# Expert weights in halves, a scatter moved ahead, and row norms between two parts of the modulation, in a two-layer hybrid block with a routed mixture of experts

## The chip, the cores and the metric

The kernel runs on one core of a Trainium2 chip. The metric is the device time of one execution in microseconds. TensorE is called PE, its weight loads PEld, VectorE DVE, ScalarE ACT and SyncE SP. SP issues nearly all DMAs.

## The reference

All data are float32: 256 tokens of width 1024, two layers, batch 1.

```python
sc = silu(c)
for l in range(2):
    mod = sc @ ada_w[l] + ada_b[l]                  # 1024 -> 6 x 1024
    sh1, sc1, g1, sh2, sc2, g2 = split(mod, 6)
    h = rmsnorm(x, norm1_g[l]) * (1 + sc1) + sh1
    p = h @ w_in[l]                                 # 1024 -> 2328
    y = concat(rmsnorm(rglru(p)), rmsnorm(nsa(p)), rmsnorm(conformer_conv(p)))
    x = x + g1 * (y @ w_out[l])
    h2 = rmsnorm(x, norm2_g[l]) * (1 + sc2) + sh2
    x = x + g2 * hier_moe(h2)
return rmsnorm(x, final_norm_g)
```

`rglru` is a gated linear recurrence over 256 channels, `nsa` an attention of 8 heads of 64 with compressed, selected and windowed keys, `conformer_conv` a gated depthwise convolution of 31 taps over 256 channels. `hier_moe` has 4 groups of 4 experts. A token takes the best group and in it the best 2 experts; for each expert `hid = silu(t @ w_gate) * (t @ w_up)` of width 512, weighted, times `w_down`. Each of the three matrices of an expert is 1024 x 512 or 512 x 1024 floats, 2 MB.

## The kernel before

**Ring and stream.** All large weights pass through a ring of six slots in SBUF, each of 128 partitions by 4096 floats (2 MB). SP loads them in one written order: for a layer its head (`HEADS`: in layer 0 `ada0` to `ada3`, then `conv`, `ada4`, `q`, `ada5`, `kv`, `win`, `lru`, `cmpk`, `cmpv`, more `ada` parts, in layer 0 the first four parts of the next layer's modulation, and `out0`, `out1`), then `ITEMS`, the expert weights. Item number c goes to slot c % 6. A load waits until PE has used the item six places before it (`used`), and PE waits for a load with `arrived`, on the slot's semaphore `loaded`. An `ada` item is a column piece of 512 of `ada_w`; `modulation` multiplies it on PE with silu(c), ScalarE copies the bank into `acc`, and `mod_cols` turns part of it into columns by transposes that VectorE reduces into `cols` and, with parameters from `param`, into `amul`.

**Start.** SP issues c, `ada0`, `ada1`, the constants, x, `ada2`, `ada3`, the parameters of layer 0, the positions, the parameters of layer 1, `conv`, and so on. `modulation` of parts 0 and 1 runs over `ada0` to `ada3`; ScalarE then takes the squares and roots of the rows of x (`row_roots`), VectorE scales the rows into `xn` (`normalize_rows`) and reduces the modulation's columns. `rows_to_hT` transposes `xn` on PE into four banks, two channel blocks k each; ScalarE (banks 0 and 2) and VectorE (banks 1 and 3) write them as `hT` with shift and scale. `rows_to_hT` on PE ends by waiting for banks 2 and 3. The first user of `hT` in a layer is the projection `conv` (`proj_ch`), the user after the second norm the router's logits (L818).

**Experts.** The 16 experts go two at a time through eight passes (`NPAIR`). The 128 rows of a pass are four quads of 32 tokens; `tiles(i)` says which quad belongs to which of the two experts (a pair is 2+2 quads in passes 0 and 5 to 7, 3+1 in passes 1 to 4). Which experts form a pair is known only after the counts are ranked: SP waits for `order` ahead of pass 1 and reads the two numbers into registers. A pass on PE is

```python
up(l, i, "g")
if i:
    scatter(l, i - 1)
selection(l, i)
up(l, i, "u")
gather_rows(l, i + 1); transpose(l, i); gather_columns(l, i + 1)
down(l, i)
```

`up` is 8 contraction steps k of four matmuls of 32 rows by 512 columns; `down` is four steps j into each of two banks h. The six items of a pass are `g0 g1 u0 u1 d0 d1`, item e holding the whole matrix of expert e, and a stage needs both. `scatter` adds the result of the pass before back into x; its operand `ysp` is made by VectorE (`result`), ScalarE (`result_hi`) and VectorE (`result_lo`) from the banks of `down`. Ahead of pass 7, PE, ACT, DVE and SP each read a flag and branch over a fallback for overfull experts (`dense_pass`), which these inputs don't take.

**Banks.** Three PSUM banks belong to ScalarE's jobs and three to VectorE's, in turn; a job on PE waits until the job three before it is drained.

Of the kernel before, what the change touches and what calls it, by code (L numbers as in the profile page):

```python
# [147 lines left out]
class Waits:  # L148
# [10 lines left out]
    def now(self, name):  # L159
# [10 lines left out]
        "o_free", "att_ss", "att_root", "att_n", "y_ready", "lg_ready", "we_ready", "lg_exp", "oh_ready", "order", "sel_ready", "down_done", "ys_ready", "ysh_ready", "ysl_ready",  # L170
# [17 lines left out]
def place(l, name):  # L188

    c = BEFORE[l] + (HEADS[l].index(name) if name in HEADS[l] else len(HEADS[l]) + ITEMS.index(name))  # L190
    return c % NSLOT, c // NSLOT


def build(nc, d, out):
# [4 lines left out]
    with ctx:  # L199
# [165 lines left out]
        def _(pe):  # L365
# [3 lines left out]
            def proj_ch(b, l, name, c0, tiles, at=0):  # L369
# [19 lines left out]
            def arrived(l, name):  # L389
                s, before = place(l, name)  # L390
                pe.wait_ge(loaded[s], 16 * (before + 1))
# [52 lines left out]
            def rows_to_hT(l, norm):  # L444
# [9 lines left out]
                wait_drained("hT", l, norm, 2)  # L454
                wait_drained("hT", l, norm, 3)
# [105 lines left out]
            def weights(l, i, kind):  # L561

                for e in range(2):
                    arrived(l, kind + str(2 * i + e))
                return [slot_of(l, kind + str(2 * i + e)) for e in tiles(i)]

            def up(l, i, kind):

                w = weights(l, i, kind)
# [9 lines left out]
                for e in range(2):  # L579
                    used[l, kind + str(2 * i + e)] = written[kind, l, i]  # L580
# [9 lines left out]
            def down(l, i):  # L590

                w = weights(l, i, "d")
                wait_drained("hidT", l, i)
                for h in range(2):
                    for j in range(FH // P):
                        for c in range(4):
                            o = c * QUAD
                            last = mm(opsum[h][o:o + QUAD, :], hidT[i % 2][:, j * P + o:j * P + o + QUAD],  # L598
# [1233 lines left out]
```

## Time and profile before

| | us |
|---|---|
| median of 3 runs | 928.25 (926.13 to 932.75) |
| the profiled execution | 927.58, of which span 925.8 |
| PE busy | 825.3 (89%) |
| DVE busy | 391.3 (42%) |
| ACT busy | 232.7 (25%) |
| L576 matmuls (g and u) | 232.9 in 2048 |
| L598 matmuls (down) | 114.9 in 1024 |
| DMA | 293.52 MB, mean 317 GB/s |

A busy share is over the whole span and mixes stages. The profile also cuts the span into 40 slices of 23.1 us; layer 0's expert passes lie in slices 11 to 20 and layer 1's in slices 30 to 39, counted from 0.

### The profile page before, as it was taken

The numbers are of one execution on the slowest core, as the hardware profiler recorded it, in microseconds if no ns is written. First come the engines' busy times: TensorE is split into PE (matmuls) and PEld (weight loads), VectorE is DVE, ScalarE is ACT, GpSimd is POOL, SyncE is SP. The second block draws the span as 40 slices with busy tenths as digits, with TensorE's granted clock in tenths as the row PEclk, the third lists the DMA queues.
The fourth block names the chain that finished last, engine by engine and source line by source line (L and its number), as shares of the span: only waits on it lengthen the run. The fifth ranks groups of instructions, "written<-read, shape, count | busy, mean of one in ns | idle before, by whom it ended". The sixth has DMA issues, their size and how long they took to land.

```text
span 925.8 us, 13833 instructions
## 1 busy us (share of the span) xinstructions
PE 825.3 (89%) x5680; PEld 435.7 (47%) x5680; DVE 391.3 (42%) x1005; ACT 232.7 (25%) x521; POOL 0.5 (0%) x5
## 2 busy tenths in 40 slices
PE   2599999998899999989879999889799999988985
PEld 0278864554433443434337786455344344333422
DVE  0159366735623232322233846673653233232223
ACT  1241066414211110111031117640411111111103
POOL 0000000000000000000000000000000000000000
PEclk8589999999899999999999999989989999999998
DMA  8998549954199999999994755950419999999971
GB/s 333 390 346 299 187 156 384 402 246 181 46 429 428 429 428 425 427 427 427 412 385 158 266 183 188 405 226 1 181 73 428 429 426 426 425 430 428 426 328 69
DMA packets 63102, 293.52 MB, mean 317 GB/s; under 512 B 2485, under 2 KB 12853, under 8 KB 50745
## 3 DMA queue, kind: packets, MB, share of 16 engines
q1 hardware_dynamic: 62880, 292.01, 78.8%
q8 instruction: 49, 0.80, 0.4%
q10 hardware_dynamic: 152, 0.54, 0.2%
q14 instruction: 21, 0.16, 0.1%
HBM read 291.49 MB, written 1.05 MB: 316 GB/s over the span
## 4 chain that ended last, share of the span: by engine, by line
PE 75%; DMA 7%; ACT 7%; DVE 6%; issue 4%; SPq 1%; ACTq 0%; DVEq 0%
PE bank L576 23%; PE bank L375 12%; PE bank L598 11%; PE bank L791 6%; PE bank L535 3%; PE bank L421 3%; PE bank L613 3%; DMA ring<-moe_w_up_in 2%; DMA ring<-ada_w_in 2%; DMA ring<-moe_w_gate_in 2%; PE bank L385 2%; PE bank L546 2%; PE bank L522 2%; PE bank L496 1%; DVE xn L1238 1%
## 5 line engine op out<-in xcount | busy, mean ns | idle before, releaser
L576 PE MATMUL bank<-ring,arena 128*32 128x512 f32 x2048 | 232.9, 608 | 21.0 <-issue 18.0
L576 PEld LDWEIGHTS bank<-ring,arena 128*32 128x32 f32 x2048 | 69.8, 112 | 167.4 <-issue 167.2
L375 PE MATMUL bank<-hT,ring 128*128 128x256 f32 x512 | 114.5, 384 | 2.9 <-ACT hT L927 2.9
L598 PE MATMUL bank<-ring,hidT 128*32 128x512 f32 x1024 | 114.9, 601 | 1.8 <-ACT hidT L962 1.6
L375 PEld LDWEIGHTS bank<-hT,ring 128*128 128x128 f32 x512 | 97.9, 192 | 21.8 <-issue 5.3
L1321 DVE TENSOR_TENSOR x<-bank,x 128x512 f32<-128x512 f32 x64 | 39.7, 683 | 99.6 <-PE bank L613 99.5
L421 PE MATMUL bank<-ring,scz 128*32 128x512 f32 x384 | 55.0, 696 | 22.5 <-DMA ring<-ada_w_in 22.5
L598 PEld LDWEIGHTS bank<-ring,hidT 128*32 128x32 f32 x1024 | 33.3, 111 | 70.9 <-issue 69.4
L1305 DVE SCALAR_TENSOR_TENSOR raw<-bank,wslot,grow 128x512 f32<-128x512 f32 x32 | 24.0, 750 | 93.1 <-PE bank L598 93.1
L791 PE MATMUL bank<-ring,yT 128*128 128x512 f32 x128 | 56.1, 593 | 2.0 <-DVE hT L1201 2.0
L1299 DVE TENSOR_TENSOR arena<-bank,arena 128x512 f32<-128x512 f32 x16 | 11.1, 692 | 94.3 <-issue 59.0
L1430 DVE SCALAR_TENSOR_TENSOR cacc<-vp,param,cacc 128x256 f32<-128x256 f32 x120 | 47.9, 474 | 0.1
L934 ACT ACTIVATE xn<-bank 128x512 f32<-128x512 f32 x16 | 9.6, 598 | 148.8 <-PE bank L535 148.8
L948 ACT ACTIVATE ysp<-raw 128x512 fp32r<-128x512 f32 x32 | 20.2, 630 | 96.4 <-DVE raw L1305 96.4
L791 PEld LDWEIGHTS bank<-ring,yT 128*128 128x128 f32 x128 | 23.8, 190 | 31.3 <-issue 27.7
L613 PE MATMUL bank<-ysp,selT 128*128 128x512 f32 x128 | 36.0, 421 | 2.9 <-DVE ysp L1312 2.9
L956 ACT ACTIVATE arena<-bank 128x512 f32<-128x512 f32 x16 | 9.6, 599 | 113.5 <-PE bank L576 113.5
L421 PEld LDWEIGHTS bank<-ring,scz 128*32 128x32 f32 x384 | 11.6, 118 | 49.5 <-issue 32.8
L1074 ACT ACTIVATE xn<-xn,mx 128x128 f32<-128x128 f32 (+1 forms) x64 | 28.4, 445 | 24.8 <-DVE mx L1151 24.8
L613 PEld LDWEIGHTS bank<-ysp,selT 128*128 128x128 f32 x128 | 21.6, 188 | 23.9 <-issue 11.7
L940 ACT ACTIVATE arena<-bank,cols,amul 128x128 f32<-128x128 f32 x64 | 24.1, 457 | 18.3 <-PE bank L546 18.3
L1151 DVE TENSOR_SCALAR arena<-bank,amul,cols 128x128 f32<-128x128 f32 x64 | 21.9, 404 | 12.8 <-PE bank L546 12.8
(247 smaller groups left out, 863.1 us busy)
## 6 DMA issues: line engine op xcount, KB each, us to landing
ring<-moe_w_gate_in SPq DMA_DIRECT2D x32, 2048.0 KB, 17.1
ring<-moe_w_up_in SPq DMA_DIRECT2D x32, 2048.0 KB, 17.2
ring<-moe_w_down_in SPq DMA_DIRECT2D x32, 2048.0 KB, 16.0
ring<-ada_w_in SPq DMA_DIRECT2D x24, 2048.0 KB, 14.7
ring<-w_in_in SPq DMA_DIRECT2D x8, 2048.0 KB, 12.9
ring<-w_out_in SPq DMA_DIRECT2D x4, 2048.0 KB, 19.2
ring<-cmp_k_w_in SPq DMA_DIRECT2D x2, 2048.0 KB, 13.2
ring<-cmp_v_w_in SPq DMA_DIRECT2D x2, 2048.0 KB, 8.4
```

The lines of the kernel that those rows point to most:

```text
L375: last = mm(b[:, at + i * S:at + (i + 1) * S], w[:, k, c0 + i * P:c0 + (i + 1) * P], hT[:, k, :], start=(k == 0), stop=(k == KD - 1))
L421: last = mm(b[o:o + 32, :], scz[:, k, :], w[:, k, :], start=(k < 4), stop=(k >= 4))
L535: last = mm(b[:, :], sel[:, t, :], part[:, t, h * CH:(h + 1) * CH], start=(part is xnh and t == 0), stop=(part is xnl and t == TT - 1))
L576: last = mm(b[o:o + QUAD, :], xg[:, k, o:o + QUAD], w[j][:, k * CH:(k + 1) * CH], start=(k == 0), stop=(k == KD - 1))
L598: last = mm(opsum[h][o:o + QUAD, :], hidT[i % 2][:, j * P + o:j * P + o + QUAD], w[c][:, j * D + h * CH:j * D + (h + 1) * CH], start=(j == ...
L613: last = mm(b[:, :], selT[i % 2][:, t, :], ysp[:, part, h * CH:(h + 1) * CH], start=(part == 0), stop=(part == 1))
L791: last = mm(out[h, t][:, :], yT[:, k, t * P:(t + 1) * P], w[:, k, :], start=(k == 0), stop=(k == 5))
L940: last = A(xg[:, k, :], b[:, (k - 4) * P:(k - 3) * P], ACT.Identity, bias=cols[:, 2, k:k + 1], scale=amul[:, 1, k:k + 1])
L1074: last = A(seg, seg, ACT.Exp, bias=mx[:, h, 2 + ty:3 + ty], accum_out=sums[:, t, 1 + ty, h:h + 1])
L1305: step(V.scalar_tensor_tensor(ys[:, h * CH:(h + 1) * CH], opsum[h][:, :], wslot[:, 2:3], grow[:, h * CH:(h + 1) * CH], ALU.mult, ALU.mult) ...
L1321: step(V.tensor_tensor(dst, b[:, :], dst, ALU.add), "dve_free")
L1430: step(V.scalar_tensor_tensor(cacc[:, ct, :], vp[:, ct, j:j + S], cw[:, ct, j:j + 1], cacc[:, ct, :], ALU.mult, ALU.add), "conv_sum" if j ...
```

## The change

- **Halves.** Item m of g, u and d now holds half m of the contraction of both experts: k 0 to 3 or 4 to 7 of g and u, j 0 and 1 or 2 and 3 of d. Each item is loaded by two DMAs of 1 MB (8 KB a partition row) instead of one of 2 MB (16 KB a row). `up` and `down` wait for half 0 at their start and for half 1 in their middle, and free half 0 in their middle with the new semaphore `half_done`. `down` runs j inside its half, both banks interleaved.
- **Scatter.** In passes 5 to 7 `scatter` and `selection` come ahead of `up(l, i, "g")`. The order on ScalarE and VectorE is the same as before.
- **Start.** ScalarE's row squares and roots come after part 0 of the modulation, ahead of part 1; VectorE's row scaling waits only for the constants; PE's `mod_cols(0, 0)` follows part 0.
- **Parameters.** Layer 0's have a semaphore of their own. Of layer 1's, six columns (24 bytes a row) are loaded at the old place and the rest by two DMAs after `kv`.
- **hT.** PE no longer waits for banks 2 and 3 at the end of `rows_to_hT`; the first `conv` group and the logits wait for bank k // 2 ahead of each even k.

The core of the diff:

```diff
+def landings():
+    slots, out = [0] * NSLOT, []
+    for l in range(L):
+        for step in [16] * len(HEADS[l]) + [32] * len(ITEMS):
+            slots[len(out) % NSLOT] += step
+            out.append(slots[len(out) % NSLOT])
+    return out
...
+                        if fresh and i == 0 and k % 2 == 0:
+                            wait_drained("hT", l, 0, k // 2)
...
-                wait_drained("hT", l, norm, 2)
-                wait_drained("hT", l, norm, 3)
...
+            def weights(l, i, kind, m):
+                arrived(l, kind + str(2 * i + m))
+                halves = slot_of(l, kind + str(2 * i + m))[:, :].rearrange("p (e n) -> p e n", e=2)
+                return [halves[:, e, :] for e in tiles(i)]
+            def half_used(l, i, kind, last):
+                last.then_inc(q["half_done"], 1)
+                used[l, kind + str(2 * i)] = ("half_done", n("half_done"))
...
                 for k in range(KD):
-                    if kind == "g" and k % 4 == 0:
-                        wait_drained("gather", l, i, k // 4)
+                    if k % 4 == 0:
+                        w = weights(l, i, kind, k // 4)
+                        if kind == "g":
+                            wait_drained("gather", l, i, k // 4)
                     for j in range(4):
                         o = j * QUAD
-                        last = mm(b[o:o + QUAD, :], xg[:, k, o:o + QUAD], w[j][:, k * CH:(k + 1) * CH],
+                        last = mm(b[o:o + QUAD, :], xg[:, k, o:o + QUAD], w[j][:, (k % 4) * CH:(k % 4 + 1) * CH],
                                   start=(k == 0), stop=(k == KD - 1))
+                    if k == 3:
+                        half_used(l, i, kind, last)
...
-                for h in range(2):
-                    for j in range(FH // P):
+                for m in range(2):
+                    w = weights(l, i, "d", m)
+                    for j, h in ((0, 0), (0, 1), (1, 0), (1, 1)) if m == 0 else ((0, 0), (1, 0), (0, 1), (1, 1)):
...
             for part in range(2):
                 for h in range(2):
                     modulation(0, part, h, 0, "ada" + str(2 * part + h))
-            pe.wait_ge(q["consts"], 32)
-            mod_cols(0, 0)
-            mod_cols(0, 1)
+                if part == 0:
+                    pe.wait_ge(q["consts"], 16)
+                mod_cols(0, part)
...
-                    up(l, i, "g")
+                    late = i >= NPAIR - 3
+                    if not late:
+                        up(l, i, "g")
                     if i:
                         scatter(l, i - 1)
                     selection(l, i)
+                    if late:
+                        up(l, i, "g")
                     up(l, i, "u")
...
             for part in range(2):
                 for h in range(2):
                     modulation(0, part, h)
-            act.wait_ge(q["consts"], 32)
-            act.wait_ge(q["x_in"], 16)
+                if part == 0:
+                    act.wait_ge(q["consts"], 16)
+                    act.wait_ge(q["x_in"], 16)
+                    row_roots({(h, t): None for t in range(TT) for h in range(2)})
...
-            vec.wait_ge(q["consts"], 32)
+            vec.wait_ge(q["consts"], 16)
             normalize_rows()
+            vec.wait_ge(q["params"], 16)
             mod_cols(0, 0)
...
+                    if l == 0 and name == "kv":
+                        for lo, hi in ((0, early[0]), (early[1], NPARAM)):
+                            sync.dma_start(param[1][:, lo:hi], d["params"][1][:, lo:hi]).then_inc(q["params1"], 16)
...
-                        load_expert(l, name[0], experts[int(name[1:]) % 2], ring[s], loaded[s])
+                        half = SLOT // 2
+                        lo = half * (int(name[1:]) % 2)
+                        for e in range(2):
+                            load_expert(l, name[0], experts[e], lo, lo + half, ring[s][:, e * half:(e + 1) * half],
+                                        loaded[s])
```

## Rows read from the trace of the kernel before

**Rows 1.** The page: busy shares, and GB/s in 40 slices of the span.

```profile
PE 825.3 (89%) x5680; PEld 435.7 (47%) x5680; DVE 391.3 (42%) x1005; ACT 232.7 (25%) x521; POOL 0.5 (0%) x5
...
GB/s 333 390 346 299 187 156 384 402 246 181 46 429 428 429 428 425 427 427 427 412 385 158 266 183 188 405 226 1 181 73 428 429 426 426 425 430 428 426 328 69
```

**Rows 2.** Timeline of the start: start us, us, engine, line, operation [idle before <-releaser].

```profile
26.74 3.64 PE L421 MATMUL bank<-ring,scz 128*32 128x512 f32 x16 [7.49 <-DMA ring<-ada_w_in]
...
32.16 3.64 PE L421 MATMUL bank<-ring,scz 128*32 128x512 f32 x16 [1.78 <-DMA ring<-ada_w_in]
...
36.48 1.28 ACT L899 ACT_TABLE_LOAD   x1
...
41.44 0.30 ACT L910 ACTIVATE stat<-stat 128x1 f32<-128x1 f32 x1
...
43.97 3.62 PE L450 MATMUL bank<-const,xn 128*128 128x128 f32 x16
...
46.41 1.93 ACT L927 ACTIVATE hT<-bank,cols,amul 128x256 f32<-128x256 f32 x4 [4.67 <-PE bank L450]
...
48.85 15.53 PE L375 MATMUL bank<-hT,ring 128*128 128x256 f32 x64 [1.26 <-ACT hT L927]
```

**Rows 3.** DMA to landing, us: issues within 24.7:25.3, within 399.65:399.9, ring within 250:260.

```profile
ring<-w_in_in SPq DMA_DIRECT2D x1, 2048.0 KB, 16.5
...
ring<-moe_w_up_in SPq DMA_DIRECT2D x1, 2048.0 KB, 23.2
...
DMA to landing us min/median/max: 7.7/11.8/15.9
```

**Rows 4.** A window: busy (count) of PE, PEld, DVE, ACT, POOL; PEclk, DMA, GB/s.

```profile
38.30:41.70 3.40, 0.14 (x2) 0.00 (x0) 0.92 (x2) 3.27 (x12) 0.00 (x0) 0.99 1.05 386
```

**Rows 5.** Timeline around the second norm of layer 0.

```profile
225.70 2.01 PE L450 MATMUL bank<-const,xn 128*128 128x128 f32 x16 [0.71 <-ACT grow L883]
...
228.96 1.06 ACT L1101 ACTIVATE xnh<-xn 128x1024 fp32r<-128x1024 f32 x1
...
229.38 1.07 PE L818 MATMUL bank<-hT,param 128*32 128x256 f32 x16 [1.67 <-ACT hT L927]
```

**Rows 6.** The chain that ended last: conv of layer 1.

```profile
487.53 14.05 PE bank L375 x64
```

**Rows 7.** PE in the expert passes: its waits ahead of L576, then the timeline.

```profile
PE bank L576 <- issue: 18.0, 8, 4.5
...
413.26 8.77 PE L576 MATMUL bank<-ring,arena 128*32 128x512 f32 x64 [2.71 <-issue]
...
424.79 7.07 PE L576 MATMUL bank<-ring,arena 128*32 128x512 f32 x64
...
447.36 8.77 PE L576 MATMUL bank<-ring,arena 128*32 128x512 f32 x64 [4.46 <-issue]
...
831.18 7.07 PE L576 MATMUL bank<-ring,arena 128*32 128x512 f32 x64 [0.65 <-DMA ring<-moe_w_up_in]
...
883.83 8.77 PE L576 MATMUL bank<-ring,arena 128*32 128x512 f32 x64 [4.38 <-issue]
...
915.23 2.24 PE L613 MATMUL bank<-ysp,selT 128*128 128x512 f32 x8 [1.46 <-DVE ysp L1312]
```

**Rows 8.** SP's first expert issues after the order; the order's cast; SP's register loads.

```profile
250.64 1.23 SPq L1705 DMA_DIRECT2D ring<-moe_w_gate_in  x2
...
688.88 0.90 SPq L1705 DMA_DIRECT2D ring<-moe_w_gate_in  x2
...
L1624 DVE CAST order<-acc x2: 164/164/164, 246.2 to 682.8; 1x14 int32<-1x14 f32 x2
...
L1736 SPq TENSOR_LOAD <-order x28: 261/271/476, 246.3 to 850.7; - x28
```

**Rows 9.** Windows: expert rows of 16 KB, then head rows of 2 KB.

```profile
262.00:440.00 178.00, 170.85 (x1398) 69.76 (x1400) 55.13 (x119) 28.88 (x58) 0.00 (x0) 0.99 1.01 427
461.00:474.00 13.00, 11.15 (x104) 3.93 (x100) 1.44 (x2) 1.23 (x2) 0.00 (x0) 1.00 1.05 386
```

More of the change, by code:

```diff
@@ L190, in place @@
     c = BEFORE[l] + (HEADS[l].index(name) if name in HEADS[l] else len(HEADS[l]) + ITEMS.index(name))
-    return c % NSLOT, c // NSLOT
+    return c % NSLOT, LANDED[c]
+def landings():
[5 more added lines that the diff above has]
+    return out
+LANDED = landings()
 def build(nc, d, out):
@@ L389, in arrived @@
             def arrived(l, name):
-                s, before = place(l, name)
-                pe.wait_ge(loaded[s], 16 * (before + 1))
+                s, landed = place(l, name)
+                pe.wait_ge(loaded[s], landed)
             def job(which, key, signalled):
@@ L590, in down @@
             def down(l, i):
-                w = weights(l, i, "d")
                 wait_drained("hidT", l, i)
-                for h in range(2):
-                    for j in range(FH // P):
+                for m in range(2):
+                    w = weights(l, i, "d", m)
+                    for j, h in ((0, 0), (0, 1), (1, 0), (1, 1)) if m == 0 else ((0, 0), (1, 0), (0, 1), (1, 1)):
                         for c in range(4):
                             o = c * QUAD
-                            last = mm(opsum[h][o:o + QUAD, :], hidT[i % 2][:, j * P + o:j * P + o + QUAD],
+                            at = (2 * m + j) * P + o
+                            last = mm(opsum[h][o:o + QUAD, :], hidT[i % 2][:, at:at + QUAD],
                                       w[c][:, j * D + h * CH:j * D + (h + 1) * CH],
-                                      start=(j == 0), stop=(j == FH // P - 1))
-                    last.then_inc(q["down_done"], 1)
-                    n("down_done")
-                for e in range(2):
-                    used[l, "d" + str(2 * i + e)] = ("down_done", n.now("down_done"))
+                                      start=(m == 0 and j == 0), stop=(m == 1 and j == 1))
+                        if m == 1 and j == 1:
+                            last.then_inc(q["down_done"], 1)
+                            n("down_done")
+                    if m == 0:
+                        half_used(l, i, "d", last)
+                used[l, "d" + str(2 * i + 1)] = ("down_done", n.now("down_done"))
             def scatter(l, i):
@@ L669, in _ @@
                 for h in range(2):
-                    last = proj_ch(act_job("conv", l, h), l, "conv", h * D_CONV, 2).then_inc(q["act_full"], 1)
+                    last = proj_ch(act_job("conv", l, h), l, "conv", h * D_CONV, 2, fresh=(h == 0))\
+                        .then_inc(q["act_full"], 1)
                 used["head", l, "conv"] = written["conv", l, 1]
@@ L992, in _ @@
                     modulation(0, part, h)
-            act.wait_ge(q["consts"], 32)
-            act.wait_ge(q["x_in"], 16)
+                if part == 0:
+                    act.wait_ge(q["consts"], 16)
+                    act.wait_ge(q["x_in"], 16)
+                    row_roots({(h, t): None for t in range(TT) for h in range(2)})
             for l in range(L):
-                row_roots(scattered(l - 1) if l else {(h, t): None for t in range(TT) for h in range(2)})
+                act.wait_ge(*((q["params1"], 32) if l else (q["params"], 16)))
+                if l:
+                    row_roots(scattered(l - 1))
                 rows_to_hT(0)
@@ L1747, in _ @@
                                 for j, name in enumerate("gud"):
-                                    load_expert(l, name, e, ring[j], loaded2[l][j])
+                                    load_expert(l, name, e, 0, SLOT, ring[j][:, :], loaded2[l][j])
                             sync.wait_ge(dense[l]["down"], TT * NX)
```

29 lines of the change are left out of this document (15 added, 14 removed).

## The prediction

> **What bounds the kernel now.** I read the page first: from slice 11 to 20 and again from slice 31 the DMA queues move some 425 to 430 GB/s while PE is busy 89% of the span [rows 1]. So TensorE and the weight stream run neck and neck in the two expert stages, and between them TensorE leads. Then the timeline of the start, where PE works little until 32 us, with the landings and the clock [rows 2 to 4], the norms inside the layers [rows 5, 6], and last PE's waits in the expert passes beside what SP does there [rows 7, 8].
>
> An expert pass on PE is g 7.0, scatter and selection 2.8, u 7.0, gather and transposes 4.0, down 6.9: 27.7 us. The stream needs six slots of 2.097 MB a pass. At 427 GB/s [rows 9] a slot is 4.91 us and a pass 29.5: 1.7 slower than PE. It uses up the lead of the ring, and from pass 4 on PE stands ahead of g [rows 7].
>
> **The change part by part.**
>
> *Row norms ahead of the second modulation pair.* Now PE is done with ada3 at 32.16 + 3.64 = 35.80, ScalarE evicts until 36.48, and only then come its table load, squares and roots (until 41.74) and VectorE's two multiplies; the xn transposes start at 43.97 [rows 2]. The squares need only x, which is queued ahead of ada2, and ada2 landed at 26.74; at 386 GB/s [rows 4] a 2.097 MB slot takes 5.4, so x was there by 21.3. The same 5.3 us chain then ends at 26.7, ahead of ada2's eviction at 30.4, and delays none. Late next is the modulation itself: after 36.48 PE does part 1's eight transposes (part 0's have moved ahead), at 3.62/16 = 0.23 each 1.8 us, until 38.3. VectorE's reductions need the parameters; those are ahead of conv in the queue, conv landed at 24.7 + 16.5 = 41.2 [rows 3], so they had landed by 35.8. ScalarE's hT came 2.44 after the first xn transpose (43.97 to 46.41): 40.8 now. If PE gets the full clock, the sixteen transposes take 2.01 instead of 3.62 [rows 2, 5], and hT starts at 39.8.
>
> *The projection waits bank by bank.* The wait for all four hT banks becomes one ahead of every second k; ScalarE makes its first bank in half of 1.94. Conv can begin 1.0 after hT starts instead of 2.44, but not before the transposes end: 42.0 at the lower clock, 40.8 at the higher, against 48.85. Conv's weights: 41.2, less the 1.7 of a 0.69 MB parameter load ahead of them of which 24 bytes a row stay: 39.5, no new wait. The clock: PE was granted 0.99 of full speed from 38.3 to 41.7, when it had nothing to do [rows 4], and then lost it; the conv group of 64 took 15.53 here and 14.05 in layer 1 [rows 2, 6]. So the start gains 6.9 if the clock stays down and 8.0 + 1.5 = 9.5 if PE meets the fast stretch. **I take 8.5**, nearer the upper end since the work ahead of 38.3 stays. In layer 1 conv started at 487.53 [rows 6]; six of its first eight k steps (0.22 each) can now run before that: **1.3**. Ahead of the router the same would give 0.8, but ScalarE copies xnh until 230.02 before it can evict the logits, whose matmuls ended at 230.45 [rows 5]: **0.4** in each layer.
>
> *Parameters of layer 1* go in two more DMAs on SP's queue behind kv, ahead of win and lru. Win is five slots behind conv: 39.5 + 5 x 5.4 + 1.7 = 68. PE needs it after conv, q and the first kv group, 40 us after its new start at 41. Nothing; without that slack 1.7.
>
> *Halves of both experts.* A slot now holds k 0 to 3 of both experts and is free when k 3 is done, 3.5 us before the end of g. (a) The stream starts earlier. Its first issue was at 250.64, right behind g [rows 8]. g's half is free at 247.1, but the order is cast at 246.2 and SP's two register loads (0.27 each, some 0.5 with their handling) put it at 247.6: 3.0 earlier. In layer 1, where the order came at 682.8 and the issue at 688.88, the half sets it: 3.5. (b) The second half may come 3.5 later. (c) SP issues twelve DMAs a pass for six, 0.4 each in 27.7: nothing. (d) Rows of 8 KB instead of 16 are not in this trace; bounds are 16 KB rows (427 GB/s) and 2 KB rows (386) [rows 9]. Per row and engine these are 614 and 85 ns, so 10 ns a row and 36.9 a KB; 8 KB rows then cost 1.6% more, 4.99 us a slot. I take that; the ends are 4.91 and 5.43.
>
> Do the waits go? Tightest is the second half of u in pass 6, two slots (9.8 us) behind g's with only 7 us of PE work between. Layer 0: landed 399.7 + 23.2 = 422.9 [rows 3]; now 419.9. PE began u at 424.79 [rows 7] after waits of about 6.3 (half of the 9.2 below, and 1.7 of clock); without them and with 2.9 of new ones (below) it begins at 421.4 and wants that half at 424.9. Slack 5.0 over 34 slots, of which 1.6% takes 2.7. Layer 1: u of pass 5 began at 831.18 when its weights landed [rows 7], slack 0; 3.5 of earlier start, 3.5 of the half and 1.5 of new wait, less under 4 of waits gone by then, leave 4.5 or more. So they go. PE's waits ahead of g sum to 18.0; 4.46 and 4.38 of it, ahead of pass 7, stay: its g weights follow those of pass 6 (413.26) by 29.5, so they were there at 442.8, and down ended at 442.9; what PE does until 447.36 is its branch on the overflow flag. 18.0 - 8.8 = 9.2, 0.65 ahead of u, and 8.77 - 7.07 = 1.7 for the clock that fell during the 2.71 [rows 7]: 11.5 for both layers.
>
> *Scatter ahead of g in passes 5 to 7.* Behind g the scatter finds its operand ready. Directly behind down it waits for VectorE, ScalarE and VectorE again: 1.46 at the end of the last pass [rows 7]. In passes 5 and 6 this is new, with g, u and the slots' release queued behind it; in pass 7 the branch hides it. If g were late, it would hide 2.8 of work. I have g on time, so it costs 4 x 1.46 = 5.8. Net of the experts: 11.5 - 5.8 = **5.7**.
>
> Sum: 8.5 + 0.4 + 1.3 + 0.4 + 5.7 = 16.3. The profiled execution took 927.6 (span 925.8), so 911.3; the median of the three runs is 0.7 above it: **912.0**.
>
> **A rule against the change.** Here 2 MB DMAs land back to back at 427 GB/s, though the first into an empty queue lands 7.7 us after its issue [rows 3], 2.8 more than 4.9: the queue hides that. The Trainium skill (DMA: Bandwidth & Descriptors, section Bandwidth) says to batch to at least 1 MiB and has 1 MB at 341 GB/s, 78% of peak; these go from 2 MB to 1 MB. An estimate by that page is 12.58 MB / 341 = 36.9 us a pass. The trace of queued DMAs does not agree, and the sum goes without it.
>
> **The rivals.**
> 1. *The row length eats the experts' gain.* At 5.15 us a slot (407 GB/s) 34 x 0.24 = 8.2 overdraws the slack by about 3 in each layer: 912.0 + 5.7 = 917.7. For it: that length is unmeasured. Against: 2 KB rows lose only 10%.
> 2. *Slower: the stream sets the pace.* If 8 KB rows run as 2 KB ones, at 5.43, 34 x 0.52 = 17.7 less the slack puts 12.7 and 13.2 on the layers: 938. It decides from 5.29 us a slot (396 GB/s), where the overdraft reaches 16.3; PE would wait at halves from pass 3 or 4 on.
> 3. *The fixed 2.8 of each DMA isn't hidden between shorter ones:* (2.8 x 34 - 5) x 2 = 180, or 1,090. Every queued landing speaks against it.
> 4. *More than I count:* the full clock at the start (1.0), and two pieces of layer 1 that ran slow (g of pass 0, the last down, 1.7 each) at speed, and part of the new scatter waits gone (2): 906.
>
> **How the numbers follow.** Chances: forecast 0.60, rival 1 0.17, rival 2 0.06, rival 3 0.02, rival 4 0.13, and 0.02 for a start that gains nothing (920.5). The forecast's own range is 908 to 916: start 6.9 to 9.5, a clock step of 1.7 either way. Down to rival 4 and up past rival 1, the range is 904 to 919. A measurement tells about 1%, 9.3 us: below 919 lie the forecast, rival 4 and most of rival 1: 0.85; within 1% 0.07; slower 0.08.
>
> **What would show it.** ScalarE's squares before 27 and conv's first matmul at 41 to 42; the first expert DMA 3 us sooner against g; 420 to 427 GB/s in the expert stretches; no wait ahead of g in passes 4 to 6 but 1.5 ahead of the scatter in passes 5 and 6, and still 4.4 at pass 7. A wait in the middle of u of pass 6 would say that the rate fell more; conv at 48 that the start hangs on something else.

## The result and the profile after

| | before | after |
|---|---|---|
| median, us | 927.47 (926.13 to 932.75, 4 runs) | 912.17 (909.78 to 915.41, 4 runs) |
| profiled execution, us | 927.58, span 925.8 | 909.78, span 908.0 |
| PE busy, us | 825.3 | 820.3 |

The ratio is 0.9845, with a 95% interval of 0.9815 to 0.9876. The forecast was 912.0 in a range of 904 to 919.

**The page of the changed kernel**, the same two lines as in [rows 1]. In slices 11 to 18 and 30 to 37 the queues now move 419 to 422 GB/s, where they moved 425 to 430.

```profile
PE 820.3 (90%) x5680; PEld 431.6 (48%) x5680; DVE 392.0 (43%) x1005; ACT 232.6 (26%) x521; POOL 0.5 (0%) x5
...
GB/s 332 387 384 303 186 275 388 407 136 186 177 422 420 421 420 420 421 420 421 411 387 237 202 186 244 405 186 1 185 157 420 422 420 422 420 420 420 419 373 70
```

**Where the time came from.** The same landmarks on PE in the two profiled executions, each time the one of before less the one of after (a norm and a pass by their start). The second column is the gain added since the landmark above.

| up to | earlier by | gained | forecast |
|---|---|---|---|
| end of conv, layer 0 | 10.05 | 10.05 | 8.5 |
| second norm, layer 0 | 10.10 | 0.05 | |
| start of g of pass 0 | 9.28 | -0.82 | 0.4 |
| end of the last down, layer 0 | 14.38 | 5.10 | 2.9 (half of 5.7) |
| end of conv, layer 1 | 14.37 | -0.01 | 1.3 |
| second norm, layer 1 | 14.35 | -0.02 | |
| start of g of pass 0 | 14.46 | 0.11 | 0.4 |
| end of the last down, layer 1 | 17.87 | 3.41 | 2.9 |

The sum is 17.9 against a forecast of 16.3. The medians differ by 15.3 only, because the profiled execution of after is 2.4 below its median and that of before is at its own. The table compares one execution with one other; what of it is the change and what the execution, the profiles of the variants tell below.

**The start.** PE's timeline, then ScalarE's (columns as in [rows 2]), then the chain that ended last (start, us, what), all of the changed kernel.

```profile
27.30 3.57 PE L436 MATMUL bank<-ring,scz 128*32 128x512 f32 x16 [4.74 <-DMA ring<-ada_w_in]
32.72 1.92 PE L436 MATMUL bank<-ring,scz 128*32 128x512 f32 x16 [1.84 <-DMA ring<-ada_w_in]
35.36 1.16 PE L446 MATMUL bank<-const,acc 128*128 128x128 f32 x8 [0.72 <-ACT acc L915]
36.61 2.01 PE L465 MATMUL bank<-const,xn 128*128 128x128 f32 x16
40.25 14.08 PE L390 MATMUL bank<-hT,ring 128*128 128x256 f32 x64 [1.63 <-DMA ring<-w_in_in]
```

```profile
21.90 1.28 ACT L931 ACT_TABLE_LOAD   x1 [0.56 <-DMA x<-x_in]
...
26.86 0.30 ACT L942 ACTIVATE stat<-stat 128x1 f32<-128x1 f32 x1
...
38.08 1.93 ACT L959 ACTIVATE hT<-bank,cols,amul 128x256 f32<-128x256 f32 x4 [2.77 <-PE bank L465]
```

```profile
25.28 14.92 DMA ring<-w_in_in
40.20 0.04 issue
40.25 14.08 PE bank L390 x64
```

The squares and roots, 36.48 to 41.74 before, now end at 27.16, and the xn transposes begin at 36.61 instead of 43.97 [rows 2]. ada3's group took 1.92 where it took 3.64, and the transposes 2.01 for 3.62: PE had the full clock. PE was done with the transposes at 40.25 - 1.63 = 38.6. The first bank of hT came a little later: in a0_after below, where conv waits for hT and for nothing else, it begins 2.63 after the transposes do, which here would be 39.2. So now the weights of conv are last, by 1.0: the chain runs through their landing at 40.20.

**The clock.** Windows, columns as in [rows 4]: the start, the router of layer 0, and the transposes and first projection of layer 1.

```profile
30.70:38.60 7.90, 5.24 (x44) 3.23 (x40) 1.51 (x8) 1.71 (x4) 0.00 (x0) 1.00 1.04 381
...
224.00:234.00 10.00, 8.80 (x34) 7.66 (x34) 3.80 (x15) 1.91 (x6) 0.00 (x0) 0.60 0.01 2
467.60:474.40 6.80, 6.07 (x22) 5.28 (x23) 3.47 (x8) 2.37 (x7) 0.00 (x0) 0.50 1.05 388
```

**Router and layer 1's conv.** PE's timeline of the changed kernel. The logits' matmuls begin 1.1 sooner after the norm than in [rows 5] but take 1.65 for 1.07, as their wait for banks lies inside; the ranks (L857) then wait for VectorE and begin 0.2 sooner, 8.41 after the transposes for 8.61. Conv of layer 1 starts 3.63 after the transposes, 4.91 before (482.62 to 487.53), and takes 15.26 for the 14.05 of [rows 6].

```profile
218.22 1.65 PE L846 MATMUL bank<-hT,param 128*32 128x256 f32 x16 [0.60 <-ACT hT L959]
...
224.01 0.58 PE L857 MATMUL bank<-acc,const 128*128 128x16 f32 x2 [2.98 <-DVE acc L1633]
...
468.33 3.65 PE L465 MATMUL bank<-const,xn 128*128 128x128 f32 x16 [3.38 <-DVE xn L1187]
471.96 15.26 PE L390 MATMUL bank<-hT,ring 128*128 128x256 f32 x64
```

**The expert passes.** First PE's waits by line (us in total, times, longest), then passes 5 to 7 of layer 0, against [rows 7]; then PE's branch (duration in ns, min, median and max, first and last start in us); last SP's first issue after the order, which was 250.64 [rows 8], and a window, which was at 427 GB/s [rows 9].

```profile
PE bank L636 <- DVE ysp L1348: 8.8, 6, 1.5
PE bank L636 <- issue: 8.4, 2, 4.4
...
PE bank L595 <- DVE arena L1187: 2.3, 2, 1.2
```

```profile
372.25 2.25 PE L636 MATMUL bank<-ysp,selT 128*128 128x512 f32 x8 [1.47 <-DVE ysp L1348]
...
375.08 13.94 PE L595 MATMUL bank<-ring,arena 128*32 128x512 f32 x128
...
401.53 2.25 PE L636 MATMUL bank<-ysp,selT 128*128 128x512 f32 x8 [1.47 <-DVE ysp L1348]
...
433.70 3.55 PE L636 MATMUL bank<-ysp,selT 128*128 128x512 f32 x8 [4.37 <-issue]
```

```profile
L874 PEldq COMPARE_BRANCH  x2: 5969/6014/6058, 427.5 to 860.4; - x2
```

```profile
238.59 3.59 SPq L1743 DMA_DIRECT2D ring<-moe_w_gate_in  x4
```

```profile
245.00:420.00 175.00, 169.90 (x1400) 68.98 (x1393) 54.27 (x115) 27.91 (x55) 0.00 (x0) 1.00 1.01 421
```

Measured from the start of g of pass 0, SP's issue comes 4.53 later for 7.29 before: 2.8 earlier, and by the same reading 3.4 in layer 1 (3.0 and 3.5 were forecast). No wait for a weight is left in the passes; L595's one kind of wait is for the gathered columns of pass 0, which was there before. In their place stand the 1.47 ahead of the scatter in passes 5 and 6 of both layers (four of the six; the other two end each layer, as before) and the branch ahead of pass 7, whose record runs from 427.5 to 433.5 and which the scatter follows at 433.70.

### The profile page after: what moved, and what is told of

It is laid out like the page before. It is cut to its first block, busy times and chain, and to the rows that moved or that the text cites. A ratio compares the mean times of both kernels' runs of the same rounds, so it can differ in the third digit from the quotient of the medians.

```text
span 908.0 us, 14043 instructions
## 1 busy us (share of the span) xinstructions
PE 820.3 (90%) x5680; PEld 431.6 (48%) x5680; DVE 392.0 (43%) x1005; ACT 232.6 (26%) x521; POOL 0.5 (0%) x5
## 4 chain that ended last, share of the span: by engine, by line
PE 80%; DVE 8%; ACT 6%; SPq 3%; issue 2%; DMA 2%; DVEq 0%; ACTq 0%
PE bank L595 25%; PE bank L619 13%; PE bank L390 12%; PE bank L817 6%; PE bank L548 4%; PE bank L636 4%; PE bank L436 3%; PE bank L559 2%; PE bank L400 2%; DMA ring<-w_in_in 2%; PE bank L535 2%; PE bank L509 1%; SPq L1738 1%; DVE xn L1274 1%; PE bank L607 1%
## 5 line engine op out<-in xcount | busy, mean ns | idle before, releaser
L595 PE MATMUL bank<-ring,arena 128*32 128x512 f32 x2048 | 226.6, 597 | 2.3 <-DVE arena L1187 2.3
L595 PEld LDWEIGHTS bank<-ring,arena 128*32 128x32 f32 x2048 | 65.8, 110 | 145.9 <-issue 145.6
L1335 DVE TENSOR_TENSOR arena<-bank,arena 128x512 f32<-128x512 f32 x16 | 11.1, 692 | 135.2 <-issue 85.8
L636 PE MATMUL bank<-ysp,selT 128*128 128x512 f32 x128 | 38.5, 445 | 17.3 <-DVE ysp L1348 8.8
L636 PEld LDWEIGHTS bank<-ysp,selT 128*128 128x128 f32 x128 | 23.5, 202 | 38.8 <-issue 16.9
L817 PEld LDWEIGHTS bank<-ring,yT 128*128 128x128 f32 x128 | 23.8, 190 | 31.4 <-issue 27.7
## 6 DMA issues: line engine op xcount, KB each, us to landing
ring<-moe_w_gate_in SPq DMA_DIRECT2D x64, 1024.0 KB, 15.5
ring<-ada_w_in SPq DMA_DIRECT2D x24, 2048.0 KB, 15.2
```

The costliest lines, as they stand in the source:

```text
L595: last = mm(b[o:o + QUAD, :], xg[:, k, o:o + QUAD], w[j][:, (k % 4) * CH:(k % 4 + 1) * CH], start=(k == 0), stop=(k == KD - 1))
L636: last = mm(b[:, :], selT[i % 2][:, t, :], ysp[:, part, h * CH:(h + 1) * CH], start=(part == 0), stop=(part == 1))
L817: last = mm(out[h, t][:, :], yT[:, k, t * P:(t + 1) * P], w[:, k, :], start=(k == 0), stop=(k == 5))
```

## The experiments

The kernels were timed in three groups, each on one chip beside runs of the kernel before: medians of before 931.1 (11 runs), 925.61 (12) and 925.53 (11). Kernels of one group compare directly. Across groups only the ratios compare, and these no better than to some 0.4%: the changed kernel itself gave 0.9845 and then 0.9800.

### First group

**a0_after** is the changed kernel again.

> The changed kernel once more, beside its variants. Forecast of every theory: 0.984 of the kernel before, 910 to 914 us, with a 1.47 us wait ahead of the scatter in passes 5 and 6 of each layer and none ahead of g.

Measured: 911.38 (909.49 to 915.46), ratio 0.9800 (0.9769 to 0.9831). The execution that was profiled took 915.46, span 913.7, 5.7 more than the other profile of the same program. By the landmarks of the table above, 2.5 of this lies in pass 7 of layer 0 and 3.2 between conv and the second norm of layer 1; in the passes before pass 7 the two agree within 0.1. Counted as in that table, this profile is 9.6 ahead of before at the end of conv, 8.9 at g, 11.5 and 11.8 at the ends of layer 0 and of layer 1's conv, 8.8 at g and 12.2 at the end. Its start differs too. Here ada3's group ran at the lower clock (3.64), and conv waited for hT, not for its weights:

```profile
38.12 2.01 PE L465 MATMUL bank<-const,xn 128*128 128x128 f32 x16
40.75 14.05 PE L390 MATMUL bank<-hT,ring 128*128 128x256 f32 x64 [0.62 <-ACT hT L959]
```

The attention window that shows the second, in both profiles (first the first one, then this one, 2.6 later as conv ended 2.5 later):

```profile
604.00:617.00 13.00, 11.66 (x73) 8.90 (x74) 6.40 (x22) 6.77 (x20) 0.00 (x0) 0.87 0.00 1
```

```profile
606.60:619.60 13.00, 12.48 (x67) 11.01 (x68) 4.51 (x18) 6.95 (x21) 0.00 (x0) 0.62 0.00 1
```

So the same program, at a granted clock of 0.87 in one execution and 0.62 in another over nearly the same work, differs by 3 us in one stage. A term under about 3 can't be read from one profile's total, only from stages at the same clock.

**e1_no_late** is the changed kernel with the scatter behind g in every pass.

```diff
-                    late = i >= NPAIR - 3
+                    late = False
```

> The changed kernel with the scatter behind g in every pass. Theory A (the scatter moved ahead is a cost, since the weights of g are there): the four waits of 1.47 us go, 5.9 us faster than the changed kernel, about 906, ratio to before 0.977. Theory B (the scatter ahead hides late weights, which is what it is for): PE then waits for g or the second half of u in passes 5 to 7, as long as or longer than the scatter's waits were; 912 or above, with those waits in the trace. The tightest place by my sum is the second half of u in pass 6.

Measured: 908.27 (906.08 to 912.14), ratio 0.9763 (0.9735 to 0.9791): 3.1 faster than a0_after, though the two intervals overlap. PE's timeline of passes 6 and 7 of layer 0:

```profile
401.00 3.62 PE L595 MATMUL bank<-ring,arena 128*32 128x512 f32 x32
405.66 3.64 PE L595 MATMUL bank<-ring,arena 128*32 128x512 f32 x32 [1.04 <-DMA ring<-moe_w_gate_in]
...
434.57 8.77 PE L595 MATMUL bank<-ring,arena 128*32 128x512 f32 x64 [4.30 <-issue]
```

The waits of 1.47 are gone, 5.9 in all, and the second half of g in pass 6 waits instead, 1.04 here and 0.90 in layer 1. From the end of down 4 to that of down 6 PE needs 1.7 and 1.9 less. The early scatter of passes 5 and 6 thus costs about 3.6, and it does hide a late weight, but only 1 us of one. This lies between the two theories, nearer A.

**e2_late_last** keeps the early scatter for pass 7 alone, behind the branch.

```diff
-                    late = i >= NPAIR - 3
+                    late = i >= NPAIR - 1
```

> The scatter ahead of g in pass 7 only, where PE's branch of 4.4 us stands ahead of it. Theory A: within 1 us of the variant without any scatter ahead, since the branch hides the scatter's operand chain; if anything 0.4 us a layer better, because the slow clock after the branch then falls on scatter and selection. Theory B: between that variant and the changed kernel.

Measured: 907.80 (905.93 to 909.50), ratio 0.9755 (0.9727 to 0.9783). Beside e1_no_late this is no difference that the runs can tell. Both stand below the changed kernel, by 3.1 and 3.6.

**e3_scatter_only** is the kernel before with this part of the change alone.

```diff
+                    late = i >= NPAIR - 3
+                    if not late:
+                        up(l, i, "g")
...
+                    if late:
+                        up(l, i, "g")
```

> The kernel before with only the scatter ahead of g in passes 5 to 7. Here g is late (1.45 us in pass 5, 2.7 in pass 6 of layer 0). Theory A: scatter and selection (2.8 us after a wait of 1.47) take the place of the wait for g, but the second slot of u then comes 9.8 us after g's while PE has only 7 us of work, so the wait moves to u: 925 to 928, 0 to 2 us faster than before, the rest only if the clock does not fall. Theory B: 3 to 6 us faster, 922 to 925. Theory C (the scatter's wait is always paid in full): 5.9 slower, 933.

Measured: 925.81 (923.87 to 928.57), ratio 0.9951 (0.9926 to 0.9976): 4.6 faster by the ratio (2.2 to 6.9 by its interval), on a kernel in which g waits for whole slots. PE's timeline of pass 6 of layer 0:

```profile
412.63 2.25 PE L613 MATMUL bank<-ysp,selT 128*128 128x512 f32 x8 [1.46 <-DVE ysp L1316]
...
423.68 7.07 PE L576 MATMUL bank<-ring,arena 128*32 128x512 f32 x64 [1.15 <-issue]
```

As in Theory A, the wait for g turns into one for the scatter's operand and one ahead of u: pass 5 of layer 0 and passes 5 and 6 of layer 1 last as long as before, within 0.1. From down 4 to down 7 each layer is 2.4 shorter all the same. In layer 0, 1.7 of this is that g of pass 6 kept the full clock (8.77 before), and in layer 1, 1.7 is that the last down did (7.07 for 8.77); the other 0.7 in each is pass 7, where the scatter (3.5 and 3.6) and no longer g meets the lower clock. The last down takes 7.07 in some profiles and 8.77 in others of one and the same kernel, so that part can't be laid to the order. So the time falls in Theory B's range, but the trace shows Theory A's trade of waits, with the clock on top. The same order gains on top of the old slots and costs some 3 on top of the new ones.

### Second group

**e4_halves_only** is the changed kernel with scatter, norms and banks as before; what stays is the halves and the split parameters.

```diff
-                    late = i >= NPAIR - 3
+                    late = False
...
-                if part == 0:
-                    pe.wait_ge(q["consts"], 16)
-                mod_cols(0, part)
+            pe.wait_ge(q["consts"], 16)
+            mod_cols(0, 0)
+            mod_cols(0, 1)
...
-                if part == 0:
-                    act.wait_ge(q["consts"], 16)
-                    act.wait_ge(q["x_in"], 16)
-                    row_roots({(h, t): None for t in range(TT) for h in range(2)})
+            act.wait_ge(q["consts"], 16)
+            act.wait_ge(q["x_in"], 16)
+            row_roots({(h, t): None for t in range(TT) for h in range(2)})
...
+                wait_drained("hT", l, norm, 2)
+                wait_drained("hT", l, norm, 3)
```

> The changed kernel with the row norms, the wait for all hT banks and the scatter back at their old places: what is left is the halves (and the parameter split). Theory A (the two halves of the gain are independent): expert stages as in the variant without a scatter ahead, 4.6 us shorter in layer 0 and 4 to 6 in layer 1, and the start as before: 921 to 923, ratio 0.990. Rival (the start was the larger part of what the halves seem to bring, since the stream's lead depends on when PE arrives): 927 or more.

Measured: 916.96 (913.41 to 918.98), ratio 0.9904 (0.9874 to 0.9935), 8.7 below its before, the ratio of Theory A. By its profile layer 0's passes are 6.15 shorter than before and layer 1's 3.9.

**e5_norms_back** undoes only the two pieces in the middle of that diff (`mod_cols` and `row_roots` at their old places).

> The changed kernel with ScalarE's row squares and roots and PE's columns back behind both modulation parts. Theory A: conv's first matmul at 47 to 48 instead of 40.3, its first group at the lower clock again (15.5 for 14.1): 8 to 9 us slower than the changed kernel, 919 to 921, ratio 0.990. Rival (conv is bound by its weights and the clock, not by the norms): 3 us slower or less, below 915.

Measured: 918.35 (916.85 to 920.88), ratio 0.9925 (0.9894 to 0.9956). PE's timeline:

```profile
32.15 1.92 PE L436 MATMUL bank<-ring,scz 128*32 128x512 f32 x16 [1.76 <-DMA ring<-ada_w_in]
...
42.24 3.11 PE L465 MATMUL bank<-const,xn 128*128 128x128 f32 x16
45.86 14.05 PE L390 MATMUL bank<-hT,ring 128*128 128x256 f32 x64 [0.52 <-ACT hT L959]
```

Conv starts at 45.86 and ends at 59.91, 5.6 later than in the changed kernel's first profile (54.33; the eight profiles with the norms moved have 53.6 to 56.3), and no weight is waited for. ada3's group takes 1.92 here too, as it does in the profile of e7_rows8k, whose start is the one of before; in a0_after it takes 3.64. So the full clock at that point does not come from the moved transposes. Nor does conv's group take the 15.5 of Theory A: it takes 14.05 to 14.08 in every profile but that of before (15.53).

**e6_banks_back** puts only the waits for banks 2 and 3 back.

```diff
+                wait_drained("hT", l, norm, 2)
+                wait_drained("hT", l, norm, 3)
```

> The changed kernel with the one wait for hT banks 2 and 3 back at the end of the transposes, at all four norms. By the prediction's terms it costs 1.3 (conv of layer 1) and 0.4 at each router, and at the start nothing, since conv's weights land at 40.2, when the last bank is drained: 2.1 us in all. Rival (what begins sooner only runs longer at the lower clock, as the segments of the changed kernel's trace suggest): 0 to 0.7.

Measured: 912.09 (910.19 to 916.63), ratio 0.9869 (0.9837 to 0.9901), 6.3 below e5_norms_back. The changed kernel itself was not in this group. Its PE timeline at the start of both layers:

```profile
37.91 2.00 PE L465 MATMUL bank<-const,xn 128*128 128x128 f32 x16
41.59 14.05 PE L390 MATMUL bank<-hT,ring 128*128 128x256 f32 x64 [1.68 <-DVE hT L1189]
...
472.32 3.16 PE L465 MATMUL bank<-const,xn 128*128 128x128 f32 x16 [3.38 <-DVE xn L1189]
476.74 15.56 PE L390 MATMUL bank<-hT,ring 128*128 128x256 f32 x64 [1.26 <-DVE hT L1189]
```

In layer 1 conv begins 4.42 after the transposes' start against 3.63 in the changed kernel. In layer 0 it is 3.68, against 3.64 where the weights are last (the changed kernel's first profile) and 2.63 where hT is (a0_after). For layer 1 all the profiles can be put side by side, by the time from the start of the transposes to the end of conv's first group: with the waits for banks 2 and 3 it is 18.96 (before), 21.23, 20.97, 18.96 and 19.98 (e3, e7, e4, e6), without them 16.70 to 18.89 in eight profiles. The means are 20.0 and 17.9. So the bank waits are worth about 2 in layer 1's conv, and up to 1 in layer 0's where the weights are not last.

The parts can also be added by medians. With 8.7 for the halves (e4) and 3.1 as the cost of the early scatter (e1), the 13.5 of this run leave 7.9 for the norms, and the 7.3 of e5_norms_back leave 1.7 for the banks. The sum, 8.7 + 7.9 + 1.7 - 3.1 = 15.2, is close to the 15.3 of the changed kernel's first timing, and short of the 19.7 of a0_after. This is an estimate: each term is uncertain by some 3, and the first group's 3.1 is used in the second.

**e9_between** puts scatter and selection between the two halves of g in passes 0 to 6, ahead of g in pass 7. Positions and the six early columns of layer 1's parameters are loaded behind `conv`.

```diff
                     if k == 3:
                         half_used(l, i, kind, last)
+                        between()
...
-                    late = i >= NPAIR - 3
-                    if not late:
-                        up(l, i, "g")
-                    if i:
-                        scatter(l, i - 1)
-                    selection(l, i)
-                    if late:
-                        up(l, i, "g")
+                    def rest():
+                        if i:
+                            scatter(l, i - 1)
+                        selection(l, i)
+
+                    if i == NPAIR - 1:
+                        rest()
+                        up(l, i, "g")
+                    else:
+                        up(l, i, "g", rest)
...
+                    if l == 0 and name == "conv":
+                        sync.dma_start(posi, d["positions"]).then_inc(q["late_in"], 16)
+                        sync.dma_start(param[1][:, early[0]:early[1]], d["params"][1][:, early[0]:early[1]])\
+                            .then_inc(q["late_in"], 16)
```

> A version of its own: scatter and selection between the two halves of g in passes 0 to 6 (ahead of g in pass 7, where PE's branch covers them), and positions and the six early parameter columns loaded behind conv. Expected: neither the scatter's wait of 1.47 nor the wait of 0.9 to 1.0 for the second half of g in pass 6, 2 us less than with the scatter ahead in pass 7 only; conv's weights 0.4 sooner: 905, ratio to before 0.973. Rival: the late half comes to light at the second half of u instead and the gain is 0 to 0.5.

Measured: 911.99 (908.24 to 914.89), ratio 0.9852 (0.9820 to 0.9884), so the 905 was missed. PE's timeline of pass 0, then the turn to pass 6:

```profile
232.50 3.64 PE L595 MATMUL bank<-ring,arena 128*32 128x512 f32 x32 [1.18 <-DVE arena L1190]
236.07 0.44 PE L566 MATMUL bank<-const,sel 128*128 128x128 f32 x2
238.36 0.61 PE L570 MATMUL bank<-acc,sel 128*128 128x2 f32 x4 [1.85 <-DVE acc L1674]
238.90 12.20 PE L595 MATMUL bank<-ring,arena 128*32 128x512 f32 x96
...
400.57 3.62 PE L595 MATMUL bank<-ring,arena 128*32 128x512 f32 x32
404.12 2.25 PE L637 MATMUL bank<-ysp,selT 128*128 128x512 f32 x8
...
406.94 10.51 PE L595 MATMUL bank<-ring,arena 128*32 128x512 f32 x96
```

The place is good in passes 4 to 6 of layer 0, which run in 27.7 with no wait at all. In pass 6 of layer 1 the second half of u is 0.96 late. And pass 0 has no scatter, and its selection waits in the middle of g for the routing weights, which VectorE makes later than that: 1.85, and behind it 96 matmuls take 12.20 for 10.51. From g to the end of down, pass 0 takes 29.6 instead of 25.8 in layer 0.

### Third group

**e7_rows8k** is the kernel before, with each 2 MB slot loaded by two DMAs of 1 MB by columns: only the row length (8 KB for 16) and the count change.

```diff
+                        src = EX[name[0]][bass.ds(experts[int(name[1:]) % 2] + l * NX, 1), :, :]
+                        for e in range(2):
+                            a, b = e * SLOT // 2, (e + 1) * SLOT // 2
+                            sync.dma_start(ring[s][:, a:b], src[:, :, a:b].rearrange("a p n -> p (a n)"))\
+                                .then_inc(loaded[s], 16)
```

> The kernel before, each 2 MB expert load as two DMAs of 1 MB by halves of the columns, so 8 KB a row; nothing is ready or free sooner. Theory A (row length costs 10 ns a row and engine, the number of DMAs nothing): 421 GB/s in the expert stretches for 427, 2.2 to 2.5 us more waiting ahead of g in each layer: ratio 1.004 to 1.006. Theory B (each DMA has a fixed cost that isn't hidden): 341 GB/s or so, over 50 us slower. Theory C (neither): 427 GB/s, ratio 1.000.

Measured: 931.89 (931.33 to 933.71), ratio 1.0067 (1.0042 to 1.0091). A window of the expert passes of layer 0:

```profile
264.00:440.00 176.00, 167.15 (x1368) 69.05 (x1364) 53.56 (x114) 27.33 (x54) 0.00 (x0) 0.99 1.01 421
```

Rows of half the length in twice as many DMAs cost 1.4% of the rate and, in a kernel that waits for the stream, 6.4 us of the time. The rate is that of Theory A, and its 1.004 to 1.006 lies in the interval; but whether the row length costs it or the number of DMAs, this run does not tell. The Trainium skill (DMA: Bandwidth & Descriptors, section Bandwidth) has 1 MB at 341 GB/s; queued back to back from SP these 1 MB DMAs ran at 421, and the measurement decides.

**e8_half_rows** splits the slot by partitions instead: two DMAs of 64 partitions with rows of 16 KB.

```diff
+                            a, b = e * P // 2, (e + 1) * P // 2
+                            sync.dma_start(ring[s][a:b, :], src[:, a:b, :].rearrange("a p n -> p (a n)"))\
+                                .then_inc(loaded[s], 16)
```

> The kernel before, each 2 MB expert load as two DMAs of 1 MB by halves of the partitions, so 16 KB a row as before and as many DMAs as in the changed kernel. Theory A: 427 GB/s, ratio 1.000. Theory B (number of DMAs): as slow as the variant with 8 KB rows or slower.

Measured: 1327.34 (1325.55 to 1331.21), ratio 1.4345 (1.4306 to 1.4383). A window and, from the page, the gate loads (count, KB each, us to landing):

```profile
400.00:420.00 20.00, 12.77 (x82) 4.72 (x78) 3.38 (x9) 0.60 (x1) 0.00 (x0) 0.74 1.01 217
```

```profile
ring<-moe_w_gate_in SPq DMA_DIRECT2D x64, 1024.0 KB, 38.4
```

Neither theory had this. The same bytes in the same number of DMAs as in e7_rows8k moved at 217 GB/s for 421, with all sixteen DMA engines shown as busy, and landed 38.4 after their issue for 15.5. What differs is the partition range of each DMA and its row length, not its size or count; and rows of 16 KB are those of the kernel before, which moved at 427. So the partition range it is. What inside the DMA engines makes it so was not tried. As a test of row length against number of DMAs the run is lost.

**e10_between_1to6** keeps pass 0's selection behind g and is else e9_between, against which the diff stands here.

```diff
-                        up(l, i, "g")
-                    else:
-                        up(l, i, "g", rest)
+                    up(l, i, "g", rest if 0 < i < NPAIR - 1 else lambda: None)
+                    if i == 0:
+                        rest()
```

> As the version with scatter and selection between the halves of g, but in passes 1 to 6 only; selection of pass 0 stands behind g again, since it waited 2 to 4 us there for VectorE's routing weights. Expected against the variant with the scatter ahead in pass 7 only: no wait of 0.9 to 1.0 for g's second half in pass 6 of either layer and conv's weights 0.4 to 0.7 sooner, 2.3 us faster, ratio to before about 0.973. Rival (what is won goes into waits at the second half of u): within 0.5.

**e2r_late_last** is e2_late_last again, beside it.

> The variant with the scatter ahead of g in pass 7 only, once more beside the version above: ratio to before 0.9755 again.

Measured: e10_between_1to6 907.39 (906.73 to 911.62), ratio 0.9809 (0.9778 to 0.9839), and e2r_late_last 907.26 (905.47 to 910.02), ratio 0.9803 (0.9774 to 0.9833). The two are equal, as the rival had it. PE's timeline of pass 6 of layer 0, first of e10_between_1to6, then of e2r_late_last:

```profile
406.61 7.07 PE L595 MATMUL bank<-ring,arena 128*32 128x512 f32 x64
414.86 3.64 PE L595 MATMUL bank<-ring,arena 128*32 128x512 f32 x32 [1.17 <-DMA ring<-moe_w_up_in]
```

```profile
403.65 3.64 PE L595 MATMUL bank<-ring,arena 128*32 128x512 f32 x32 [1.17 <-DMA ring<-moe_w_gate_in]
```

With the scatter between the halves of g, g's second half is there in time and u's is late by the same 1.17. Once PE stands for nothing else in passes 4 to 6, it meets the stream itself, and the order on PE only chooses where: pass 6 takes 29.10 and 29.20.

The fastest kernel found is the changed one with `late = i >= NPAIR - 1`: 907.8 and 907.3 in two groups, 3.6 below the changed kernel in the first, and 0.976 and 0.980 of before. e1_no_late and e10_between_1to6 can't be told from it.

## Why the prediction came out, point by point

The median came within 0.2 us of the forecast. So close a hit is luck: the same kernel gave 0.9845 of before on one chip and 0.9800 on another, some 4 us apart. The terms did less well one by one, and misses of both signs cancel.

- **Start, 8.5 forecast, 10.05 between these two profiles, above the range of 6.9 to 9.5.** The moved norms did what was said: the squares ended ahead of ada2's eviction, and the modulation was last. Two steps failed. The clock was taken for something that the change gives back. It is the execution's: ada3's group runs at either level with the norms moved (1.92, and 3.64 in a0_after) and not moved (1.92 in e7_rows8k, 3.64 before), and conv's group takes 14.05 without the change too (e3, e4, e5, e7), so the 1.5 for it was not the change's. And the step "39.5, no new wait" failed: the weights were issued at 25.3 for 24.7 and landed at 40.20, 0.7 later than worked out, which cost 1.0. Without it, at the same clock, this pair would have gained 11.1. Over all profiles, conv ends at 62.8 on average in the four with the old start (before, e3, e4, e7; 61.6 to 64.4) and at 54.8 in the seven with the whole of the new one: 8.0, so that the 8.5 is nearer the mean than the pair of the table is.
- **Conv of layer 1, 1.3 forecast, nothing in this pair.** It did begin 1.28 sooner, but its group took 15.26 for 14.05: granted clock 0.50 (1.2 GHz) from 467.6 to 474.4, from before the transposes, behind PE's wait of 3.38. That is this execution and not the rule: of the seven other profiles without the bank waits, conv's group takes 14.05 in four and 14.9 in three, and its end comes 2.1 sooner on average than with them (e6_banks_back above). The step holds, and the table hides it.
- **Router, 0.4 forecast in each layer, -0.8 and +0.1 in this pair.** The logits' wait moved into their own matmuls. From the norm's transposes to the ranks it is 8.41 for 8.61: the step gains 0.2 of its 0.4, in both layers and in every profile without the bank waits (8.38 to 8.41). The -0.8 is the stretch from the ranks to g of pass 0, which took 10.05 for 9.04 in layer 0, at a granted clock of 0.60; before it had 0.71 over the like stretch. In a0_after it took 9.18 and in the ten other profiles (all but e8_half_rows) 9.09 to 9.47, so it is this execution and not the change.
- **The rate.** 8 KB rows were put at 1.6% more time a slot from the 16 KB and 2 KB rows; 427 to 421 GB/s is 1.4%, in the changed kernel and in e7_rows8k alone. The size came out; that it is the row and not the number of DMAs stays open. Rivals 1 to 3 fell with it. (With the slacks of 5.0 and 4.5 that rival 2 uses, rival 1's price would be 6.9 and not 5.7.) Of rival 4 the full clock at the start came true in one of the changed kernel's two profiles; its other pieces did not, and its 906 was not reached.
- **The slack and its place.** The waits for weights went, as said. The place that was named as tightest, u's second half in pass 6, was not the one that e1 and e2 hit: there g's second half was late, by 0.5 to 1.2. With the scatter ahead of g, neither is late: the step "I have g on time" left out this credit. u's half does become the tight one, late by 1.17, when scatter stands between the halves (e10_between_1to6).
- **Scatter ahead of g, 5.8 forecast as its cost.** The four new waits are there at 1.47, as said. What the step missed is that without them PE reaches a half that hasn't landed, so that they replace waits of 1.04 and 0.90. By e1_no_late the cost is 3.1 by the medians and 3.6 by the passes 5 and 6: this term was mis-sized by 2 or more.
- **The experts as a whole, 5.7 forecast, 8.5 in this pair.** A pass without waits takes 27.73 from one down to the next. Before, passes 4 to 6 of both layers took 13.1 more than that, where 11.5 was booked, and passes 5 and 6 now take 6.2 more, where 5.8 was: 6.9 net. The step that failed is the price of a wait. The listed idle time begins at the end of down, 7.07 after its start, but without a wait the next group begins 6.89 after it, so each of these seven waits costs some 0.2 more than is listed. The rest was in no term: pass 7 gained 0.8 and 0.9, because behind the branch the scatter (3.55 for 2.25, granted clock 0.55) and no longer g (8.77 for 7.07, [rows 7], granted clock 0.55 at first) meets the lower clock. By the medians above, halves less scatter come to 5.6.
- **The branch** ahead of pass 7 stayed, 4.37 and 4.07 as against 4.46 and 4.38. The branch instruction has a record of 5.97 and 6.06.

## What to carry to other kernels

Two cures for the same wait don't add: a reordering that gained 4.6 us (2.2 to 6.9) while loads came in whole slots cost some 3 once they came in halves, so time each part on top of the other and not only on top of the old kernel. When a chain at the start is shortened, list every other input with its landing time and work out both clocks for all the work ahead, since the next bound here was a weight that arrived 1.0 us after the operand it is multiplied with. Before a gain or a loss of a us or two is laid to the change, look at the same stretch in the profiles of variants that share it: the transposes and first group of conv in layer 1 took 2.2 us more in one profile than in another of like kernels (18.89 and 16.70), with the clock. Split a load along its columns and keep all 128 partitions in every DMA.

## What the runs showed of the hardware that was not expected

- Loads of 64 partitions each, queued in turn for the lower and the upper half, ran at 217 GB/s with the DMA engines shown busy, and whole-partition loads of the same size and count at 421 (e8_half_rows, e7_rows8k).
- Two profiled executions of one program differed by 5.7 us in span, nearly all of it in two stretches. In one PE was granted 0.62 and 0.87 of full speed over like work, in the other the last down of layer 0 took 8.77 for 7.07 at 0.81 and 1.00.
- PE stood 4.07 to 4.46 ahead of pass 7 in the kernels of before and after for a branch over a block that isn't run (its record lasts 5.97 to 6.17), and the first group behind it then ran at the lower clock (granted 0.55 at first; g 8.77 for 7.07, or the scatter 3.55 for 2.25).
